# The block sums T2 and T4 of a transformer block's feed-forward weights, on POOL instead of the vector engine

**Trace summary.** How to read it: one execution, slowest core, us unless ns; L and a number is a source line. 1 busy time by engine, 2 the same in 40 slices (tenths; PEclk the granted TensorE clock), 3 DMA queues, 4 the chain that set the end, 5 groups by cost and what they waited for, 6 DMA issues and landing times.

```text
span 379.7 us, 5665 instructions
## 1 busy us (share of the span) xinstructions
PE 363.0 (96%) x2170; PEld 313.8 (83%) x2170; DVE 282.4 (74%) x388; ACT 229.1 (60%) x378; POOL 37.7 (10%) x63
## 2 busy tenths in 40 slices
PE   6899999999999999999999989899999999999992
PEld 5898889876777778888899978899899999999981
DVE  0976973946757646578487659999799999998574
ACT  4995426976656646045366357777677869675423
POOL 4212000000000100000021011011111111100002
PEclk9999999999999999999999999999999999999998
DMA  7997657674332363309254886988999999963002
GB/s 235 360 389 266 239 183 236 213 252 169 110 112 90 113 222 132 110 20 327 97 192 169 233 237 188 331 233 239 258 299 282 277 300 291 292 166 113 0 2 110
DMA packets 43910, 76.79 MB, mean 202 GB/s; under 512 B 2880, under 2 KB 22080, under 8 KB 43632
## 3 DMA queue, kind: packets, MB, share of 16 engines
q1 hardware_dynamic: 38528, 66.59, 51.1%
q0 software_dynamic: 4176, 9.64, 12.7%
q10 hardware_dynamic: 1184, 0.27, 0.3%
HBM read 75.44 MB, written 1.05 MB: 201 GB/s over the span
## 4 chain that ended last, share of the span: by engine, by line
PE 78%; DVE 8%; DMA 6%; ACT 4%; issue 2%; POOL 1%; SPq 0%; ACTq 0%; DVEq 0%; POOLq 0%
PE ps L1231 24%; PE ps L1233 23%; PE ps L1232 23%; PE ps L1238 4%; DMA t_raw<-in_w_ff_dram 2%; DMA raw<-in_w_ff_dram 2%; PE ps L1352 2%; PE ps L1378 2%; DMA xs<-in_x_dram 2%; DVE wlo L1043 1%; ACT prob L614 1%; DVE t_lo L1072 1%; DVE wlo L1063 1%; DVE wlo L1066 1%; DVE negmax L914 1%
## 5 line engine op out<-in xcount | busy, mean ns | idle before, releaser
L477 ACT ACTIVATE whi<-raw 128x1024 fp32r<-128x1024 f32 (+3 forms) x124 | 118.6, 1007 | 24.9 <-PE ps L1233 23.3
L803 DVE TENSOR_TENSOR wlo<-raw,whi 128x1024 fp32r<-128x1024 f32 (+3 forms) x68 | 73.8, 1119 | 19.5 <-ACT whi L477 19.4
L1231 PE MATMUL ps<-whi,xT_hi 128*128 128x512 f32 (+3 forms) x208 | 79.0, 380 | 1.9 <-DVE wlo L803 1.6
L1233 PE MATMUL ps<-whi,xT_lo 128*128 128x512 f32 (+3 forms) x208 | 75.6, 363 | 0.0
L1232 PE MATMUL ps<-wlo,xT_hi 128*128 128x512 f32 (+3 forms) x208 | 75.3, 362 | 0.0
L1231 PE MATMUL ps<-xT_hi,whi 128*128 128x256 f32 x224 | 63.6, 284 | 2.5 <-ACT prob L730 2.5
L1232 PE MATMUL ps<-xT_lo,whi 128*128 128x256 f32 x224 | 63.4, 283 | 0.0
L1233 PE MATMUL ps<-xT_hi,wlo 128*128 128x256 f32 x224 | 63.4, 283 | 0.0
L1231 PE MATMUL ps<-whi,lat_hi 128*128 128x512 f32 (+1 forms) x132 | 51.6, 391 | 1.0 <-DVE lat_lo L1103 1.0
L1232 PE MATMUL ps<-wlo,lat_hi 128*128 128x512 f32 (+1 forms) x132 | 50.9, 386 | 0.0
L1233 PE MATMUL ps<-whi,lat_lo 128*128 128x512 f32 (+1 forms) x132 | 50.8, 385 | 0.0
(11 more groups left out here) (133 smaller groups left out, 496.5 us busy)
## 6 DMA issues: line engine op xcount, KB each, us to landing
raw<-in_w_ff_dram SPq DMA_DIRECT2D x32, 1024.0 KB, 6.7
raw<-in_w_in_dram SPq DMA_DIRECT2D x14, 1024.0 KB, 6.0
raw<-in_w_out_dram SPq DMA_DIRECT2D x4, 1024.0 KB, 5.0
t_raw<-in_w_ff_dram SPq DMA_DIRECT2D x12, 256.0 KB, 7.6
raw<-in_w_ff_dram POOLq DMA_DIRECT2D x12, 256.0 KB, 4.5
t_raw<-in_w_ff_dram POOLq DMA_DIRECT2D x12, 256.0 KB, 6.3
gates<-in_b_gate_dram POOLq DMA_DIRECT2D x2, 1024.0 KB, 5.9
raw<-in_w_o_a_dram SPq DMA_DIRECT2D x2, 1024.0 KB, 4.8
```

The costliest lines, as they stand in the source:

```text
L477: return nc.scalar.activation(dst, src, ACT.Copy, scale=scale)
L803: nc.vector.tensor_tensor(wlo[:, s, h * w:(h + 1) * w], raw[:, s, h * w:(h + 1) * w], whi[:, s, h * w:(h + 1) * w].bitcast(F32), ALU.subtr ...
L1231: nc.tensor.matmul(dst, a_hi, b_hi, start=start, stop=False)
L1233: return nc.tensor.matmul(dst, a_lo, b_hi, start=False, stop=stop)
```

**Starting point.**

| what | us |
|---|---|
| median of three runs | 380.51 (380.41 to 380.63) |
| the profiled execution: its own time | 381.57 |
| the profiled execution: span of the profile | 379.7 |
| TensorE (PE) busy | 363.0 (96%) |
| vector engine (DVE) busy | 282.4 (74%) |
| ScalarE (ACT) busy | 229.1 (60%) |
| POOL busy | 37.7 (10%) |

**Reference program.**

```python
h2 = rmsnorm(x, g_mlp[l])
u = jax.nn.relu(jnp.einsum('bsd,df->bsf', h2, w_ff1[l]))
x = x + jnp.einsum('bsf,fd->bsd', u * u, w_ff2[l])
```

**Modification.** POOL gets a function `block_sums` and calls it after each `sum_blocks`, whose DMA makes T1; the vector engine's function and its calls go. The sums are the same, in the same buffer. The wait for the buffer was on `w2_hi` (ACT has read the half before; the vector engine's own reads came earlier in its order) and is now on `w2_lo` (the vector engine has read it too).

```diff
+            def block_sums(c, p):
+
+                s = (U_FF + 2 + p) % SLOTS
+                e = 2 * (c - 1) + p
+                b12, b21, b22 = (raw[:, s, b * HALF:(b + 1) * HALF] for b in (T1, B21, B22))
+                t2, t4 = t24_raw[:, 0, :], t24_raw[:, 1, :]
+                pool.wait_ge(t1_summed[p], c * 16)
+                if e:
+                    pool.wait_ge(w2_lo, 4 * e)
+                pool.tensor_tensor(t2, b12, b22, ALU.add).then_inc(t_part, 1)
+                pool.wait_ge(t_part, e + 1)
+                pool.tensor_tensor(t4, t2, b21, ALU.add).then_inc(t24_ready, 1)
...
                     for c in range(1, FAST):
                         for p in range(2):
                             sum_blocks(c, p)
+                            block_sums(c, p)
...
-            def block_sums(c, p, first=False):
-
-                s = (U_FF + 2 + p) % SLOTS
-                b12, b21, b22 = (raw[:, s, b * HALF:(b + 1) * HALF] for b in (T1, B21, B22))
-                t2, t4 = t24_raw[:, 0, :], t24_raw[:, 1, :]
-                dve.wait_ge(t1_summed[p], c * 16)
-                if not first:
-                    dve.wait_ge(w2_hi, c * 8 + 4 * p - 8)
-                nc.vector.tensor_tensor(t2, b12, b22, ALU.add).then_inc(t_part, 1)
-                dve.wait_ge(t_part, c * 2 + p - 1)
-                nc.vector.tensor_tensor(t4, t2, b21, ALU.add).then_inc(t24_ready, 1)
...
-                block_sums(c, 1)
...
-                    block_sums(c + 1, 0)
...
-            block_sums(1, 0, first=True)
```

**After the run.** Slower: a run takes 0.82% more time than it did.

With the two block sums on POOL the kernel takes 384.03 us (383.25 to 384.46, four runs). The kernel before, run beside it, took 380.57. The ratio is 1.0082, with a 95% interval of 1.0066 to 1.0098: slower by 0.8%, which is 3.1 us by the ratio and 3.5 us by the medians.

A forecast was written before the change was run, and what follows sets the result against it. The vector engine was taken to bound the feed-forward loop, at 11.4 us a half chunk against TensorE's 10.6 to 10.7. A loss of up to 8 us, cut to 4.5 us added, gave 385.0 us, range 378.8 to 390.5.

The forecast's parts named there:

- The direction: Whole kernel: slower by over 0.2%, chance 0.60, as POOL and the vector engine exclude each other for a whole instruction.
- The price of a pair: Feed-forward loop, POOL: the two moved 128x512 additions take 2.3 us per half chunk, also charged to the vector engine.
- 1.34 was forecast: Feed-forward loop, vector engine: taking away its two 128x512 additions removes 1.34 us per half chunk.
- the loss of 0.7 us on each of some eleven half chunks: Feed-forward loop: vector engine needs 11.4 us a half chunk against TensorE's 10.6 to 10.7, about 0.7 us lost each.
- The loop's term: Feed-forward loop: about 0.7 us over some eleven half chunks, up to 8 us in all, entered as 4.5 us.
- a share for buffers and overlap: Feed-forward loop: buffers running ahead at the start and overlap with vector engine waits give back nearly half of 8 us.
- The strongest way to the other side: Feed-forward loop: POOL reads at little cost, 1.34 us per half chunk is free, about 379.2 us; faster by over 0.2%: 0.30.

The follow-up runs named there:

- second profile: The changed kernel run once more with no edit, profiled again: 384.30 us, ratio 1.0089 against the kernel before.

**Why the prediction was right, and where it was wrong.**

**The direction was right, for the reason given.** The prediction was that POOL and the vector engine exclude each other, so that moving two additions to POOL makes the vector engine slower instead of faster. It was read from a 128x1 POOL operation that took 1.14 us instead of 0.19 while a two-input subtraction ran. This is the main cause: with POOL writing for as long at the same place but reading nothing, the kernel took 379.45 us against 384.03 for the change, and the vector engine was busy 268.6 us instead of 289.5. And two additions on POOL that nobody waits for, put into the kernel before, made it slower by 3.6% (394.71 us). The Trainium skill, SBUF — State Buffer, section "Who interferes with whom", says that a vector instruction with two SBUF inputs contends with a POOL instruction that reads SBUF, and not with one that only writes it. The traces agree: two inputs on POOL cost the vector engine 0.87 us an addition, and writes cost it nothing that can be seen. The same section calls the contention an exclusive lock; an operation with one input, about 1.5 us long, cost the vector engine only 0.25 us on average, so there the measurement decides.

**The price of a pair was too high by a third, and its source was weak.** It was taken as 2.3 us, from a 128x128 operation with one input and four times its length as the most. An addition of 128x512 took POOL 1.28 us at the shortest, which is above that most of 1.16; a pair took 2.6 us at the shortest and 3.2 on average. The vector engine paid less than POOL's time, 1.7 us (20.9 us over 12 pairs; 1.6 in a second profile). With 1.2 us removed (1.34 was forecast), its busy time grew by 0.6 us a half chunk (282.4 to 289.5 over 12), where the forecast had 1.0.

**The step that failed is the loss of 0.7 us on each of some eleven half chunks.** It set the vector engine at 11.4 us a half chunk against TensorE's 10.6 to 10.7, from a busy time of 10.47 in one window. Counted from start to start over two half chunks, before, the vector engine took 10.17 us each (271.75 to 292.08), and after the change 10.78 (271.14 to 292.69). Against TensorE's 10.6 that is short by 0.2 us a half chunk and not by 0.7. The largest loss is a single place near 243 us, where TensorE had already waited 1.00 us for the vector engine before the change: its next products started 1.30 us later (245.55 against 244.25). Over the eleven half chunks behind it TensorE lost 1.1 us in all (117.91 us for 116.79 in the kernel where POOL only writes), at three starts and not at every one; in the second profile 0.9.

**A term was missing.** Behind such a gap TensorE's granted clock can fall, and the prediction put nothing down for it. With only one of the two sums on POOL, TensorE idled 1.8 us, was then granted 0.53 and 0.62 for 4 us, and lost 1.6 us. In six of eight runs of the change the mean clock is 0.990 to 0.993, against 0.995 in the two with a profile, and the span 0.5 to 1.5 us longer.

So the loss of the change is about 1.3 us at the gap, 0.9 to 1.1 us in small delays behind it, and about 1 us (0.8 and 1.3, the medians less the profiled times) that goes with the lower clock. That adds up to 3.2 and 3.5 us, against 3.5 measured. The profile before shows only part of it because it holds a delay of 0.77 us from a late DMA; its time is 1.0 us above the median of its kernel.

That the forecast of 385.0 us came out 1.0 us from the measured one is luck in part. The loop's term was worked out as up to 8 us and then cut to 4.5 by a share for buffers and overlap that no row gave; it was still too large (2.2 to 2.4 us measured, with the gap), and the clock's term was missing.

**What the removal was worth.** The strongest way to the other side was 379.2 us, with the additions free on POOL. Such a kernel exists, in effect, where POOL only writes: 379.45 us. With the sums left out altogether it was 380.08. So the gain that the change was after was at most 1.4 us, since TensorE had few gaps to fill.

What stays open: no trace of the changed kernel itself caught the clock's fall, so that part of its loss is inferred; and that the other runs of the kernel before lack the delay of 0.77 us is inferred from their times.

**What to carry to other kernels.**

Moving an elementwise operation with two SBUF inputs to POOL doesn't take it off a vector engine that itself does such operations: here it saved 1.2 us of busy time a pair and cost 1.7, and the kernel became 0.8% slower. Before moving work, look in the trace for a POOL instruction that overlaps a vector instruction, and compare its length with the same form elsewhere. Count an engine's spare time from start to start over a whole period of the loop, and look for the loss where that engine has no lead, not in the average half chunk.

**What the runs showed of the hardware that was not expected.**

A POOL operation with one input of 128x512 took 1.48 us at the least and held the vector engine up by 0.25 us on average; an addition with two inputs took 1.28 us at the least and held it up by 0.87; a write of the same size took 0.53 us and held up nothing. That fits a POOL instruction that keeps the vector engine out only while it reads, but no run here shows when it reads, and the kinds of operation differ too.

TensorE's clock fell to the lower level after an idle time of 1.8 us in one run and after three of 2.6 to 2.9 us in another, at 1.6 us for each fall. It stayed at the full level after 2.5 us in both profiles of the changed kernel, and after two idle times of 1.0 us. Runs of one kernel, without any edit, differ by this: with one sum on POOL the three of lower mean clock have spans of 380.5 to 380.8 us and the seven others 378.7 to 379.9. In the changed kernel the means suggest the same.
